# Pool's order of loads in a hybrid decoder block: the first head's value weights go ahead of the two modulation blocks of the last S5 block

### What is the reference?

```python
mod = (silu(c) @ w_ada + b_ada)[:, None, :]
sh1, sc1, g1, sh2, sc2, g2 = jnp.split(mod, 6, axis=-1)

h = rms_norm(x, norm1_w) * (1.0 + sc1) + sh1
q, k, v, g, u = jnp.split(h @ w_in, [D_RET, 2*D_RET, 3*D_RET, 4*D_RET], axis=-1)
q, k = rotary(q), rotary(k)                      # 4 heads of 256
ret_out = silu(g) * head_group_norm(retention(q, k, v))
ssm_g = gelu(s5_scan(u, ...))                    # 64 groups of 16 channels, complex state 64
ssm_out = ssm_g * sigmoid(ssm_g @ w_glu + b_glu)
x = x + g1 * (concatenate([ret_out, ssm_out]) @ w_out)

h = rms_norm(x, norm2_w) * (1.0 + sc2) + sh2
gate, up = jnp.split(h @ w_gate_up, 2, axis=-1)
x = x + g2 * ((silu(gate) * up) @ w_down)
return rms_norm(x, final_norm_w)
```

### What was edited?

Pool's list of pending loads is reordered: `("wv", 0)`, the value weights of head 0, is taken from behind the two blocks of `ap` 7 and put in front of them. The list was `wk 0, ap 7 (first), ap 7 (second), wv 0, ap 8 (first), ...` and becomes `wk 0, wv 0, ap 7 (first), ap 7 (second), ap 8 (first), ...`. The slots, the waits of each load, and the programs of the other engines stay as they are.

```diff
+def early_v(blocks):
+
+    i = blocks.index(("ap", 7, 0))
+    return blocks[:i] + [("wv", 0)] + [b for b in blocks[i:] if b != ("wv", 0)]
 ...
     for block in pending + [("wu", 2)]:
         pool_load(e, d, t, s, block)
-    pending = middle_blocks()[3:] + late_blocks()
+    pending = early_v(middle_blocks()[3:] + late_blocks())
     for cc in range(8):
         wsum(cc, 0); wsum(cc, 1)
```

### What does the profiler show before the change?

The page is one execution under the profiler, slowest core; times in us unless marked ns, Lnnn a source line. Parts: engine busy times, 40 slices in busy tenths (PEclk is TensorE's granted clock), DMA queues, the critical chain, the costliest instruction groups (busy, mean ns, idle before and its releaser), DMA issues.

```text
span 1921.4 us, 25815 instructions; the slowest of 8 cores (1895.5 to 1921.4 us)
## 1 busy us (share of the span) xinstructions
PE 1682.8 (88%) x9800; PEld 891.0 (46%) x9800; DVE 669.2 (35%) x1093; ACT 451.7 (24%) x724; POOL 329.0 (17%) x418
## 2 busy tenths in 40 slices
PE   0228789978779999999989999999999999999995
PEld 0007675434347766744434444444444444444442
DVE  1473464879963143243631100011111111112245
ACT  1213355556512212331430000000000000002231
POOL 1464120423442232110000000000000000000112
PEclk9658899989889999999989999999999999999997
DMA  9999553577579777599925343424454443426895
GB/s 215 231 174 199 99 128 66 113 137 155 147 144 176 136 138 132 102 250 180 173 43 109 66 88 66 74 48 78 74 109 78 73 81 66 88 48 119 151 160 180
DMA packets 50487, 235.16 MB, mean 122 GB/s; under 512 B 5056, under 2 KB 15296, under 8 KB 30784
## 3 DMA queue, kind: packets, MB, share of 16 engines
q0 software_dynamic: 27648, 179.32, 53.5%
q1 hardware_dynamic: 22720, 54.20, 8.9%
HBM read 398.13 MB, written 14.68 MB: 215 GB/s over the span
## 4 chain that ended last, share of the span: by engine, by line
PE 75%; DMA 11%; DVE 9%; issue 2%; ACT 1%; POOL 1%; DVEq 0%; SPq 0%; ACTq 0%; POOLq 0%
PE psum L938 31%; PE psum L947 16%; PE psum L849 6%; PE psum L840 5%; PE psum L929 5%; PE psum L765 5%; DMA ring<-w_ada 2%; DMA xb<-xT 2%; DVE w L1422 2%; DMA ring<-w_out 2%; DMA ring<-w_in 2%; PE psum L783 2%; DVE acc L1258 1%; PE psum L915 1%; DMA xp<-po 1%
## 5 line engine op out<-in xcount | busy, mean ns | idle before, releaser
L938 PE MATMUL psum<-h,ring 128*128 128x512 bf16 x2816 | 611.5, 380 | 9.3 <-ACT sgb L1221 9.3
L938 PEld LDWEIGHTS psum<-h,ring 128*128 128x128 bf16 x2816 | 276.2, 98 | 344.0 <-issue 14.1
L947 PE MATMUL psum<-act,ring 128*128 128x512 bf16 x1408 | 304.5, 379 | 2.1 <-DVE act L1645 2.1
L1645 DVE TENSOR_TENSOR act<-psum,sgb 128x512 bf16<-128x512 f32 x88 | 60.8, 692 | 533.0 <-PE psum L938 529.9
L947 PEld LDWEIGHTS psum<-act,ring 128*128 128x128 bf16 x1408 | 137.6, 98 | 168.8 <-issue 3.6
L1221 ACT ACTIVATE sgb<-psum 128x512 bf16<-128x512 f32 x88 | 52.4, 597 | 689.0 <-PE psum L938 688.5
L1589 DVE SCALAR_TENSOR_TENSOR x<-psum,g,x 128x512 f32<-128x512 f32 x96 | 72.1, 751 | 294.8 <-PE psum L947 229.3
L840 PE MATMUL psum<-h,ring 128*128 128x512 bf16 x512 | 116.3, 389 | 17.6 <-DMA ring<-w_in 12.2
L765 PE MATMUL psum<-ring,h 128*128 128x256 bf16 x1024 | 120.4, 283 | 6.0 <-DMA ring<-w_in 6.0
L556 POOL DMA_DIRECT2D ring<-w_gu x44 | 23.2, 528 | 542.5 <-PE psum L938 435.5
L783 PE MATMUL psum<-h,ring 128*128 128x512 bf16 x512 | 115.6, 385 | 0.0
(11 more groups left out here) (217 smaller groups left out, 1597.1 us busy)
## 6 DMA issues: line engine op xcount, KB each, us to landing
ring<-w_ada POOLq DMA_DIRECT2D x48, 1024.0 KB, 16.1
ring<-w_gu POOLq DMA_DIRECT2D x44, 1024.0 KB, 7.9
ring<-w_dn POOLq DMA_DIRECT2D x48, 704.0 KB, 7.3
ring<-w_in POOLq DMA_DIRECT2D x24, 1024.0 KB, 16.1
xb<-xT SPq DMA_DIRECT2D x16, 1024.0 KB, 28.9
ring<-w_out POOLq DMA_DIRECT2D x16, 1024.0 KB, 19.5
x<-xmT SPq DMA_DIRECT2D x4, 2048.0 KB, 27.5
out<-x SPq DMA_DIRECT2D x32, 256.0 KB, 3.3
```

The lines of the kernel that those rows point to most:

```text
L938: ins = e.matmul(p, w[:, int(kind == "up"), kc, :], t.h2[:, kc, tok(g)], start=(kc == 0), stop=(kc == 15))
L947: ins = e.matmul(p, w[:, k, :], t.act[:, k, tok(g)], start=(k == 0), stop=(k == 21))
L1645: e.tensor_tensor(t.act[:, f % 22, tok(g)], p, t.sgb[k % 2][:], op=ALU.mult).then_inc(free_of(s, ("up", f, g)), 1)
```

### How long did it take before?

| | |
|---|---|
| time, median of 3 runs | 1924.86 us (1924.81 to 1925.27) |
| profiled execution, span of the slowest core (core 5) | 1921.4 us |
| spans of the other cores | 1895.5 to 1917.1 us |
| PE busy | 1682.8 us (88%) |
| chain that ended last | PE 75%, DMA 11%, DVE 9%, issue 2% |
| L840 (`q`, `k`), 512 matmuls | 116.3 us busy, idle before it 17.6 us, of which 12.2 on `ring<-w_in` |
| L849 (`v`, `g`), 1024 matmuls | 113.3 us busy, idle before it 0.0 us |
| q0, Pool's queue of weights | 179.32 MB, 53.5% of 16 engines' span |

### What happened to the run time?

The kernel needs nearly the same time, 0.33% more.

| | before | after |
|---|---|---|
| median of seven runs each | 1924.81 us | 1932.19 us |
| ratio, 95% interval | | 1.0033 (1.0020 to 1.0045), 3.9 to 8.7 us slower |
| profiled execution, slowest core | 1921.4 us (core 5) | 1930.5 us (core 7) |
| spans of all cores | 1895.5 to 1921.4 us | 1907.0 to 1930.5 us |

The ratio goes by the undisturbed runs alone, which after the change lie between 1928.54 and 1932.19 us with a median of 1931.5 us; the other three of its seven, 2097.81 us and more, had one die (four of the eight cores) at a lower clock and stay out of the ratio though they count in the median.

A forecast was written before the change was run, and what follows sets the result against it. The prediction took TensorE, held here by Pool's queue of weights, to set the end. Block delay 5.7 us plus clock 2.0 us gave 7.7 us more, 1932.3 us, range 1928.8 to 1935.0; slower 0.88.

The forecast's parts named there:

- Nobody waited for the value weights: Value matmuls at L849: values wanted only at about 569.8 us, idle before them 0.0, so loading earlier buys nothing.
- both modulation blocks move back by 5.7 us: Pool's weight queue: blocks land at about 559 and 565 us; TensorE waits about 1.4 then 5 us, leaving 5.7 us later.
- The clock: Matmuls after TensorE's wait: 16 took 5.53 us where 32 take 7.08 at full speed; up to 2.0 us lost.
- nothing given back: After the modulation unit: keys, y, values are TensorE's own chain and dependent loads move along, so the 5.7 us stays.
- a slip of 3 us with the clock unmoved: Rival on Pool's queue: neighbouring blocks overlap, second modulation block slips 3 us, end about 1927.5 us; within 0.2% 0.09.
- a wait for the values that the trace didn't show: Rival at the value matmuls: a faster kernel would need such a wait; faster 0.03.
- On every core: Whole kernel: the summed loss of 5.7 + 2.0 = 7.7 us was claimed for every core.

### Why was the prediction right?

**Main cause.** The second modulation block of the last S5 block lands one block later on Pool's queue (4.8 us), TensorE's fixed order gives it no other unit to run while it waits, and it comes out of the wait at half clock (2.2 us). The four cores that set the time are the later ones: in each pair of cores (0 and 1, 2 and 3, ...) one reaches this place some 13 us behind the other. In the mean they needed 7.1 us more from the issue of the key weights to the first `v` matmul (33.8 to 40.9 us); the kernel became 3.9 to 8.7 us slower (ratio 1.0033, interval 1.0020 to 1.0045). With the same order of loads, but TensorE's modulation unit run after the key matmuls, the wait was 0.0 us on five of the eight cores and 1.3 to 2.6 us on the other three, and the median 1925.36 us, against 1924.8 us before the change.

**Nobody waited for the value weights.** The prediction gave nothing for having them earlier, since the idle time before the `v` and `g` matmuls was 0.0 us before. It is 0.0 us after too:

```profile
L855 PE MATMUL psum<-ring,h 128*128 128x256 bf16 x1024 | 113.3, 273 | 0.0
```

**The blocks land in the order of their issue, and the last one counts.** Predicted: both modulation blocks move back by 5.7 us, with waits of about 1.4 and 5 us. In the trace of the changed kernel's slowest core the waits are 1.06 and 4.26 us, 5.3 us in sum, and this is also the mean of the four later cores, which had waited 0.9 us before. Measured as landing after the issue of the key weights, the second block came 4.8 us later on the four later cores (23.2 to 28.0 us) and 6.1 us later on the earlier ones (19.6 to 25.7 us). So the mechanism held, and the term was 0.9 us too big for the cores that set the time. It was worked out from 10 us of one core that moved 1.85 MB in them (5.7 us for 1.05 MB); core 2 moved 2.04 MB in the same window, which gives 5.1 us, and in the changed kernel the last two of the four blocks landed 4.9 us apart on each of the later cores. That each block costs by itself was not part of the forecast and is not so: with the value weights between the two blocks, which leaves the first in its place, the later cores lost 8.3 us from the issue of the keys to the first `v` matmul. The Trainium skill, page "DMA: Bandwidth & Descriptors", section "Two DMAs through the same engine are not ordered", says that descriptors of one queue of one DMA engine start in order but are pipelined, and that only the completion semaphore tells of a landing. No trace here shows blocks that passed one another: on all eight cores the four landed in the order of issue, the last two of the slowest core 23.0 and 27.9 us after the first issue.

**The clock.** Predicted 2.0 us, from 16 key matmuls that took 5.53 us after a wait of 5.37 us. Measured on the later cores: 0.4 us in the second half of the unit (1.04 us for 8 matmuls, where they take 0.61) and 1.8 us in the keys (mean 8.9 us for 32 matmuls, where they take 7.1), 2.2 us in sum, on the slowest core at a granted clock of 0.50 from 565 to 571 us. The row that the term was read from had its 16 matmuls at a mean granted clock of 0.65. With 26 extra matmuls in front of the modulation unit, which fill the wait with 5.8 us of work, the keys took 7.08 us on seven of the eight cores, the granted clock of core 1 stayed at 1.00, and on three of the later cores the stretch from the issue of the keys to the first `v` matmul was 2.1 us shorter than with the idle wait. The Trainium skill, page "TensorE: Matmul & The Clock Gate", section "HAM oscillation — how this bites in real kernels", says that a wait on a DMA can throttle TensorE so that the work behind it starts cold; the trace agrees, the fall to half clock lying inside the 4.26 us wait. On the earlier cores part of the keys ran at full clock again (7.6 to 9.1 us), and filling the wait gained 1.2 us there.

**The sum, and nothing given back.** Measured 4.84 + 2.24 = 7.1 us against the 5.7 + 2.0 = 7.7 us of the prediction, which gave 1932.3 us where the median is 1932.19 us. That these agree to 0.1 us is luck: one term was 0.9 us too big and the other 0.2 us too small, 1932.19 us is the highest of the four undisturbed runs (their median is 1931.5 us), and by the ratio the loss is 6.4 us. That the rest passes the delay on held: from the first `v` matmul to the end the later cores took 1349.5 us before and 1348.6 us after. The kernel before, with TensorE held for 5.8 us by extra matmuls at this place and the loads in their old order, lost 5.1 us on the same stretch and ran at 1.0020 (1.0000 to 1.0040) of its time. The rivals of the prediction named a slip of 3 us with the clock unmoved (1927.9 us by that sum, not 1927.5), or a wait for the values that the trace didn't show; neither came.

**"On every core" held for the size, not for the way.** On the four earlier cores TensorE had not waited for the modulation blocks before the change, so part of the 6.1 us went into that slack and 5.2 us of waiting came out of it; with about 1.8 us lost to the clock behind it they lost 6.9 us all the same.

### What carries over to other kernels?

On this full queue a load put in front delayed the last one that it passed by 4.8 to 6.1 us, about its own transfer, so the order of issue should be the order of need; look which of the passed blocks has the least slack, as only the last of them that a unit needs sets the delay. When a block can't come earlier, move a unit that needs nothing new in front of the one that waits: 7 us of key matmuls hid the whole late landing on five of eight cores. Count a wait of TensorE of some 4 to 5 us with the clock behind it, here 2 us more.

### What did the runs show of the hardware?

The loads of the two cores of a pair went slower where both ran at once. In six profiles with 24 pairs, 22 had one later and one earlier core, 10 to 15 us apart at this place. In the other two (cores 4 and 5, once in the changed kernel with TensorE's modulation unit moved behind the keys, once in the changed kernel with the wait filled by 26 matmuls) both came late together, and the second modulation block landed 30.4 to 32.1 us after the issue of the keys, where the later cores of the other pairs in these two profiles had 28.0 to 29.1. These were the cores with the longest stretches, 37.3 and 34.1 us where the others had 32.5 to 32.9, and 42.8 and 43.6 us where the others had 38.7 to 39.0. The windows 545 to 565 us of the filled changed kernel, in this order: core 4, core 5, both loading at once, then core 1, whose partner was 14 us ahead:

```profile
545.00:565.00 20.00, 12.56 (x48) 5.23 (x49) 12.10 (x22) 1.94 (x3) 4.28 (x6) 0.69 1.02 165
545.00:565.00 20.00, 12.31 (x47) 5.19 (x48) 13.26 (x24) 2.37 (x3) 5.61 (x7) 0.69 1.01 163
545.00:565.00 20.00, 16.20 (x62) 6.72 (x62) 12.17 (x21) 0.92 (x2) 6.30 (x7) 0.76 1.02 195
```

165 and 163 GB/s against 195, at the same DMA share of about 1.0. Of this Pool's queue of weights wrote 163 GB/s on cores 4 and 5 and 178 on core 1 (3.25, 3.26 and 3.56 MB in the 20 us). The weights are float32 in HBM and bf16 in SBUF, so as an estimate from these figures twice as much is read for them, about 325 GB/s a core against 356. The Trainium skill, page "HBM Reference", section "Specifications (TRN2)", says that the two cores of a pair share one HBM, about 358 GB/s each when both stream and about 425 GB/s for one alone; the trace agrees in direction, under both figures. No run varied the pair's timing on purpose, so that the shared HBM is the cause of the slower stretches is argued, not shown. What is plain is that the full share says nothing of the rate: the 16 engines look as busy at 163 as at 195 GB/s.

Part of the long stretches of that pair is the clock, which fell around waits of 2.62 and 2.26 us too. With the modulation unit moved behind the keys, core 4 waited 2.62 us, and 12 `y` matmuls behind the unit took 3.81 us instead of 2.12, at a granted clock of 0.50 from 571 to 573 us; core 5 waited 2.20 us and its 12 took 2.12 us. In the changed kernel with the wait filled core 5 waited 2.26 us and left the wait at a granted clock of 0.51, while a wait of 1.69 us on core 4 cost nothing in the clock. The 12 matmuls of core 4:

```profile
569.97 3.81 PE L834 MATMUL psum<-uM,BD 128*128 128x512 bf16 x12
```
